# Transformer block pair in float32: turned loads of x, one wide value product, and the w_ada product moved

## The chip, the cores and the metric

The kernel runs on one core of a Trainium2 chip. The metric is the device time of one execution, in microseconds. Before the change it is 3722.73 us, the median of 3 runs (3720.36 to 3723.24).

## The reference

The input x is 2048 tokens by 1024 channels, and everything is float32.

```python
# first block
p = rmsnorm(x, norm1_g) @ w_in          # 2560 columns: u, q, k, v (4 heads x 2 x 64), sq, sk, sv (4 heads x 64)
a = pool_mixer(u)                       # trailing means over 2, 4, 8, 16 tokens, then 64x64 maps
b = diff_attention(q, k, v)             # (softmax(q1 k1) - lam * softmax(q2 k2)) v, causal, headwise norm
c = stick_breaking_attention(sq, sk, sv)  # reverse cumulative sums in log space, causal, headwise norm
x = x + concat(a, b, c) @ w_out
x = x + (silu(rmsnorm(x) @ w_gate) * (rmsnorm(x) @ w_up)) @ w_down   # 2816 hidden columns
x = rmsnorm(x, final_norm_g)
# second block
shift, scale, gate = split(silu(c_2) @ w_ada_2 + b_ada_2)    # w_ada_2: 1024 x 3072, one row of c_2
h = rmsnorm(x) * (1 + scale) + shift
y = concat(gmlp(h @ w_in_2), retention(h @ w_in_2)) @ w_out_2
x = x + gate * rmsnorm(y, g_post_2)
```

## The kernel before

**Precision.** Each large product is made of three TensorE products: both factors are split into a high part (rounded to the float32r kind, written by ScalarE) and a low part (the rest, by VectorE or GpSimd), and high x high, high x low and low x high are summed (`product`, lines 1442, 1443, 1444).

**Tiling.** The 2048 tokens are four chunks of 512. The factor of the tokens lies channel-major in `BIG` (`bigh`, `bigl`: 8 groups of 128 channels x 512 tokens). To get there, a chunk is loaded token-major into `XH`, squared on ScalarE for its norm (`square`), scaled into `XS` (`scale`), turned by TensorE 128 x 128 at a time into PSUM, and split from there by ScalarE and VectorE (`turn_x`, lines 1520, 1735, 2030). The two halves of a chunk (256 tokens) are the two values of `g`. The weights come through `RAW` in halves of 1024 columns, are split by ScalarE and GpSimd into four places of `WF` (`split_w`, lines 1680, 2429), and from chunk 0 on the weights of the later stages are also kept in HBM already split (`keep_w`, `fetch_w`).

**Order of the work.** `order_of_work` writes one list of steps, and each engine's program takes from that list, in order, the steps that are its own. Two generators feed it. `projections` first does the w_in products of all four chunks (ten blocks of 256 columns each: u, q, q, k, k, v, v, q, k, v), then for each chunk w_out, the FFN (33 blocks), the second block's products with its mixers, and w_out_2. `attention` walks all heads of a chunk. At each `yield` of the first generator a digit of `HALF_STEPS` says how many half steps of the second are put in. With the projections of a chunk yielding 41 times, the first 82 digits are zero, so chunk 0's attention begins with the projections of chunk 2. It has to be over before the last block of chunk 3's projections (`yield "att", 0`).

**Value blocks.** A value block is `t_block`: the tokens are the stationary factor and 256 weight columns move (96 products a block). `t_wide` is the same with 512 moving columns, from two weights at once. ScalarE evicts a value unit (`store_v`, line 1750) and its own queue writes it to HBM (`put_v`, lines 1773 and 1781). The last value block of a chunk (the sticks') goes out by 8 transfers a unit.

**The w_ada product.** `ada_steps` runs beside the projections from block 4 of chunk 0 on. SyncE's queue brings w_ada_2 as 24 pieces of 128 x 1024 into two places of `KVF`, and VectorE multiplies each by a column of silu(c) and adds it to `ACC` (lines 2208 and 2211). Then 16 one-column products of TensorE (line 1593; each is two instructions) and two with 512 columns (line 1602) sum over the partitions. These places belong to the attention's keys and values (`kv_first`). `gw_steps`, which turns four 128 x 128 matrices of the gMLP and stores them, follows behind it (`itertools.chain`).

**Stick outputs.** A tile's weighted values stand in PSUM bank 7. `fold_out` sums two parts of them on VectorE (line 2148), and two half steps later (`FB = 2`) `turn_out` turns them into bank 6 (line 1583), which is also the bank in which the attention's probabilities are turned (`turn_p`, line 1550), and `take_turned` reads them from there.

**The end of the mixers.** Each mixer head is written to HBM (`store_yu`) and read again token-major (`load_y2`) after the last retention head has been stored, to be turned for w_out_2.

## Time and profile before

| | |
|---|---|
| median of 3 runs | 3722.73 us |
| the profiled execution | 3722.33 us |
| its span, first to last instruction | 3720.7 us |
| mean granted TensorE clock | 0.989 |
| TensorE products, busy | 3607.2 us (97%) |
| TensorE weight loads, busy | 3106.6 us (83%) |
| VectorE, ScalarE, GpSimd busy | 51%, 45%, 22% |
| moved by DMA | 759.82 MB, mean 204 GB/s |

A product's duration covers its way through the array, and the next one starts long before it ends. What one costs a full TensorE is the distance between two starts, and it is read from the timeline. The granted clock is a share of 2.4 GHz: in a stretch it is 1.0 (2.4 GHz), 0.5 (1.2 GHz), or between them where the level changed within it.

### The profile page before, as it was taken

The numbers are of one execution on the slowest core, as the hardware profiler recorded it, in microseconds if no ns is written. First come the engines' busy times: TensorE is split into PE (matmuls) and PEld (weight loads), VectorE is DVE, ScalarE is ACT, GpSimd is POOL, SyncE is SP. The second block draws the span as 40 slices with busy tenths as digits, with TensorE's granted clock in tenths as the row PEclk, the third lists the DMA queues.
The fourth block names the chain that finished last, engine by engine and source line by source line (L and its number), as shares of the span: only waits on it lengthen the run. The fifth ranks groups of instructions, "written<-read, shape, count | busy, mean of one in ns | idle before, by whom it ended". The sixth has DMA issues, their size and how long they took to land.

```text
span 3720.7 us, 51945 instructions
## 1 busy us (share of the span) xinstructions
PE 3607.2 (97%) x19752; PEld 3106.6 (83%) x19752; DVE 1887.3 (51%) x4056; ACT 1683.5 (45%) x3457; POOL 802.0 (22%) x704
## 2 busy tenths in 40 slices
PE   8999999999999999999999999999999999999998
PEld 7888888888887898888878888888878988888797
DVE  4346564554656665446655555434568752111443
ACT  4334654556655554445644444434456642111322
POOL 3444333554444331100011010110000000000100
PEclk9999999999999999999999999999999999999999
DMA  6877667677776667545454555555454464545454
GB/s 181 259 242 226 201 198 246 236 271 260 265 274 214 208 237 296 187 169 193 165 190 147 181 201 201 178 192 186 143 215 153 142 241 181 196 179 202 173 188 151
DMA packets 328203, 759.82 MB, mean 204 GB/s; under 512 B 53138, under 2 KB 212882, under 8 KB 271635
## 3 DMA queue, kind: packets, MB, share of 16 engines
q1 hardware_dynamic: 266898, 720.83, 55.7%
q10 hardware_dynamic: 61056, 35.67, 3.7%
q8 instruction: 158, 2.59, 0.3%
q14 instruction: 91, 0.74, 0.1%
HBM read 581.00 MB, written 175.39 MB: 203 GB/s over the span
## 4 chain that ended last, share of the span: by engine, by line
PE 87%; DVE 5%; ACT 3%; DMA 2%; ACTq 1%; issue 1%; POOL 0%; SPq 0%; DVEq 0%
PE PS L1442 24%; PE PS L1444 23%; PE PS L1443 23%; PE PS L1550 3%; PE PS L1560 3%; PE PS L1541 2%; PE PS L1542 2%; PE PS L1574 2%; PE PS L1520 1%; DVE BIG L2030 1%; ACTq L1781 1%; ACT BIG L1735 1%; DMA KVF<-in_w_ada 0%; ACTq L1766 0%; POOL WF L2429 0%
## 5 line engine op out<-in xcount | busy, mean ns | idle before, releaser
L1442 PE MATMUL PS<-BIG,WF 128*128 128x512 f32 (+1 forms) x1792 | 684.3, 382 | 7.9 <-DVE BIG L2030 6.5
L1444 PE MATMUL PS<-BIG,WF 128*128 128x512 f32 (+1 forms) x1792 | 673.2, 376 | 0.0
L1443 PE MATMUL PS<-BIG,WF 128*128 128x512 f32 (+1 forms) x1792 | 672.7, 375 | 0.0
L1442 PE MATMUL PS<-WF,BIG 128*128 128x256 f32 (+1 forms) x1888 | 646.6, 342 | 10.1 <-POOL WF L2429 5.1
L2429 POOL TENSOR_TENSOR WF<-RAW,WF 128x512 fp32r<-128x512 f32 x380 | 504.0, 1351 | 640.8 <-ACT WF L1680 640.5
L1444 PE MATMUL PS<-WF,BIG 128*128 128x256 f32 (+1 forms) x1888 | 632.2, 335 | 0.0
L1443 PE MATMUL PS<-WF,BIG 128*128 128x256 f32 (+1 forms) x1888 | 631.6, 335 | 0.0
L1442 PEld LDWEIGHTS PS<-WF,BIG 128*128 128x128 f32 x1888 | 361.0, 191 | 48.7 <-ACT BIG L1724 5.2
L1442 PEld LDWEIGHTS PS<-BIG,WF 128*128 128x128 f32 x1792 | 339.9, 190 | 68.3 <-ACT BIG L1735 4.8
L1444 PEld LDWEIGHTS PS<-BIG,WF 128*128 128x128 f32 x1792 | 339.3, 189 | 62.4
L1443 PEld LDWEIGHTS PS<-WF,BIG 128*128 128x128 f32 x1888 | 361.1, 191 | 36.2 <-issue 1.9
L1444 PEld LDWEIGHTS PS<-WF,BIG 128*128 128x128 f32 x1888 | 360.4, 191 | 36.8
L1443 PEld LDWEIGHTS PS<-BIG,WF 128*128 128x128 f32 x1792 | 339.9, 190 | 58.4 <-issue 0.5
L2456 POOL TENSOR_TENSOR AT<-XS,AT 128x512 fp32r<-128x512 f32 x88 | 114.2, 1298 | 1151.2 <-ACT AT L1852 1151.2
L1789 ACT ACTIVATE PP<-PS,SM 128x512 f32<-128x512 f32 (+3 forms) x320 | 199.3, 623 | 341.3 <-DVE SM L2101 333.6
L2101 DVE TENSOR_REDUCE SM<-PS 128x1 f32<-128x512 f32 (+3 forms) x320 | 193.5, 608 | 160.1 <-PE PS L1542 155.7
L2190 DVE TENSOR_TENSOR XH<-PS,XH 128x512 f32<-128x512 f32 x224 | 150.5, 686 | 204.3 <-PE PS L1444 204.1
L1680 ACT ACTIVATE WF<-RAW 128x1024 fp32r<-128x1024 f32 x190 | 199.3, 1054 | 113.4 <-issue 91.5
L2133 DVE TENSOR_TENSOR PT<-PS,PT 128x512 fp32r<-128x512 f32 (+3 forms) x160 | 97.5, 610 | 276.8 <-ACT PT L1802 275.9
L1442 PE MATMUL PS<-WF,AT 128*128 128x512 f32 x584 | 234.8, 402 | 0.0
L1443 PE MATMUL PS<-WF,AT 128*128 128x512 f32 x584 | 230.7, 395 | 0.0
L1444 PE MATMUL PS<-WF,AT 128*128 128x512 f32 x584 | 230.6, 395 | 0.0
(230 smaller groups left out, 6250.6 us busy)
## 6 DMA issues: line engine op xcount, KB each, us to landing
WF<-scratch_WS SPq DMA_DIRECT2D x264, 1024.0 KB, 5.0
scratch_WS<-WF SPq DMA_DIRECT2D x110, 1024.0 KB, 6.7
W<-scratch_WS SPq DMA_DIRECT2D x66, 1024.0 KB, 5.0
RAW<-in_w_in SPq DMA_DIRECT2D x84, 512.0 KB, 4.7
KV<-scratch_KS SPq DMA_DIRECT2D x60, 512.0 KB, 5.8
QQ<-scratch_QS SPq DMA_DIRECT2D x192, 128.0 KB, 5.0
XH<-in_x SPq DMA_DIRECT2D x32, 512.0 KB, 7.1
scratch_QS<-STG ACTq DMA_DIRECT2D x96, 128.0 KB, 3.8
```

The costliest lines, as they stand in the source:

```text
L1442: pe.matmul(o, Ah, Bh, start=first, stop=False)
L1443: pe.matmul(o, Ah, Bl, start=False, stop=False)
L1444: return pe.matmul(o, Al, Bh, start=False, stop=last)
L1550: m = pe.transpose(PS[6][:, 128 * i:128 * i + 128], src[:, 128 * i:128 * i + 128], ident)
L1560: m = pe.matmul(PS[7][:, 0:128], whole(s)[:, 128 * i:128 * i + 128], vv[:, i, :], start=first and i == 0, stop=last and i == w // 128 - 1, ...
L1680: act.activation(half_of(n)[0], rawp(n), ACT.Copy).then_inc(*inc("w_hi", ("w_hi", n)))
L1789: act.activation(probs(s)[:, 0:w], PS[4 + b][:, 0:w], ACT.Exp, bias=nm, accum_out=sm).then_inc(*inc("p_exp", ("ex", x, r)))
L2101: dve.tensor_reduce(nm, PS[4 + b][:, 0:w], AX, ALU.max, negate=True).then_inc(*inc("row_max", ("mx", x, r)))
L2133: dve.tensor_tensor(lo, PS[6][:, 0:w], hi.bitcast(F32), ALU.subtract).then_inc(*inc("p_lo", ("tl", x, r)))
L2190: dve.tensor_tensor(dst, PS[b][:, :], dst, ALU.add).then_inc(*inc("residual", ("res", u)))
L2429: pool.tensor_tensor(lo, rawp(n)[:, 512 * i:512 * i + 512], hi.bitcast(F32), ALU.subtract).then_inc(*inc("w_lo", ("w_lo", n, i)))
L2456: pool.tensor_tensor(lo, gated(s), hi.bitcast(F32), ALU.subtract).then_inc(*inc("act_lo", ("al", u)))
```

## The change

1. For chunks 1 to 3, x is loaded channel-major from a turned copy in HBM (`x_turned`, an added input) into `XS` (`load_xt`). The token-major copy is still loaded, for the squares, which now go in place. The four columns of 1/rms are spread over the partitions by four transposes of a broadcast column (`spread`), VectorE multiplies by them and by norm1_g (`weigh_x`, 8 instructions of 128 x 512), and `split_x` splits into `BIG` (4 instructions of 512 columns on ScalarE and 4 on VectorE for each half).
2. The first two value blocks of each chunk are one `t_wide` with 512 columns, and `put_v` writes a unit with one transfer where it took two.
3. The w_ada product runs beside the gate and up blocks of chunk 0's FFN, in 48 pieces of 128 x 512 with three places in `XS`, one group of 512 columns after the other. `gw_steps` starts at block 4 of chunk 0. The keys' and values' loads lose their wait (`kv_first`).
4. `turn_out` writes into bank 7 and comes one half step after the fold (`FB = 1`). The next tile's first `pv_sb` waits for `take_turned` in place of `fold_out`, and `fold_out` itself is issued half a step earlier.
5. The last retention head is written straight into the tiles that are turned for w_out_2. `load_y2` is issued behind that head's `ret_out` and reads the other columns only. The splits of these turned tiles are one instruction for two channel groups.
6. The steps around pooling, x loads and squares come one block earlier from chunk 1 on. A chunk's projections yield 49 times, and `HALF_STEPS` is new: 48 zeros, then 1, 2. The sums of the digits over the four chunks' projections were 0, 1, 50, 43 and are 1, 22, 39, 35. The order of the buffers in SBUF differs.

```diff
 def weight_order():
-    return [("w_in", "cols", [(c0, 256)]) for _ in range(NC) for _, c0, _ in blocks_in()] + NC * blocks_chunk()
+    r = []
+    for kind, c0, i in blocks_in():
+        if (kind, i) == ("v", 0):
+            r += wide("w_in", [(c0, 512)])
+        elif (kind, i) != ("v", 1):
+            r.append(("w_in", "cols", [(c0, 256)]))
+    return NC * r + NC * blocks_chunk()
-FB = 2
+FB = 1
...
+        def ada_steps(free):
+            do(("load_ada_rows",))
+            for na in range(50):
+                if na < 48:
+                    do(("load_ada", na, free))
+                if na >= 2:
+                    do(("ada", na - 2))
+                    n, g = (na - 2) // 8, (na - 2) % 8
+                    if g == 7:
+                        b, before = bank.take(("modc", n) if n < 4 else ("gpa", n - 4))
+                        do(("ada_cols", n, b, before) if n < 4 else ("ada_rows", n - 4, b, before))
+                yield
...
-            rd, made = (("n1", c + 1), scaled("n1", c + 1, 0)) if c < NC - 1 else (("y", 0), (("y", 0, 0),))
-            return lambda kps: turn_round(rd, 0, made, rd[0], (("mm", mm["n"] - 2),), kps=kps)
+            if c < NC - 1:
+                return lambda kps: split_x(c + 1, 0, (("mm", mm["n"] - 2),), kps)
+            return lambda kps: turn_round(("y", 0), 0, (("y", 0, 0),), "y", (("mm", mm["n"] - 2),), kps=kps)
...
+            def spread(c, b, before):
+                for g in range(2):
+                    on.wait_ge("rstd", "n1", c, g)
+                for t in range(4):
+                    m = pe.transpose(PS[b][:, 128 * t:128 * t + 128], RSTD[:, t:t + 1].broadcast_to([128, 128]), ident)
...
+            def weigh_x(c, k, b):
+                dve.scalar_tensor_tensor(xt[:, k, :], xt[:, k, :], G1C[:, k:k + 1], PS[b][:, :], ALU.mult,
+                                         ALU.mult).then_inc(*inc("x_weighed", ("xw", c, k)))
+            def split_x(c, g, ks, free):
+                ts = slice(256 * g, 256 * g + 256)
+                dve.tensor_tensor(bigl[:, ks[0]:ks[1] + 1, ts], xt[:, ks[0]:ks[1] + 1, ts], bigh[:, ks[0]:ks[1] + 1, ts].bitcast(F32),
+                                  ALU.subtract).then_inc(*inc("x_lo", ("xl", ("n1", c), g, ks[1])))
...
-                _, o_before = oring.take(("o2" if en == 128 else "of", c, j, qt))
+                _, o_before = oring.take(("o2", c, j, qt))
...
-                    m = pe.transpose(PS[6][:, 128 * r:128 * r + 128], folded(qt)[:, 128 * r:128 * r + 128], ident)
+                    m = pe.transpose(PS[7][:, 128 * r:128 * r + 128], folded(qt)[:, 128 * r:128 * r + 128], ident)
...
+                    if h == 3:
+                        for g in range(2):
+                            do(("load_y2", c, g, tuple(ystores) + (("rc", c, 3), ("rst", c, 3, 4))))
...
+                to = yb4 if h < 3 else og[:, :, 896:1024]
```

## Rows read from the trace of the kernel before

**Rows 1.** The page, its first two parts: TensorE busy, by fortieths, and its clock.

```profile
PE 3607.2 (97%) x19752; PEld 3106.6 (83%) x19752; DVE 1887.3 (51%) x4056; ACT 1683.5 (45%) x3457; POOL 802.0 (22%) x704
PE   8999999999999999999999999999999999999998
```

**Rows 2.** Windows: busy time of each engine, clock, DMA share, GB/s.

```profile
0.00:605.00 605.00, 545.46 (x3287) 487.21 (x3287) 307.69 (x667) 272.96 (x574) 236.41 (x192) 0.96 0.73 220
605.00:1120.00 515.00, 510.74 (x2593) 430.32 (x2592) 291.43 (x571) 310.02 (x637) 246.91 (x208) 1.00 0.74 258
1120.00:3721.00 2601.00, 2551.01 (x13877) 2189.03 (x13875) 1288.21 (x2818) 1100.50 (x2247) 318.65 (x304) 0.99 0.54 190
```

**Rows 3.** Waits of TensorE, 0 to 605 us: total, times, longest.

```profile
PE PS L1520 <- ACT XS L1714: 11.1, 1, 11.1
PE PS L1541 <- DMA QQ<-scratch_QS: 10.6, 2, 9.1
PE PS L1583 <- DVE PT L2133: 8.4, 7, 1.4
PE PS L1442 <- POOL WF L2429: 5.1, 5, 2.1
PE PS L1541 <- ACT PP L1789: 4.4, 2, 4.1
PE PS L1550 <- ACT PP L1824: 2.4, 1, 2.4
PE PS L1541 <- DVE PP L2179: 2.2, 1, 2.2
```

**Rows 4.** Windows inside the projections.

```profile
108.30:150.00 41.70, 38.75 (x234) 34.10 (x233) 18.31 (x30) 20.37 (x35) 17.91 (x12) 1.00 0.97 308
150.00:165.00 15.00, 9.82 (x68) 9.58 (x67) 3.60 (x9) 5.14 (x10) 4.78 (x4) 0.77 0.49 129
240.00:262.00 22.00, 20.51 (x91) 15.95 (x89) 9.11 (x19) 7.27 (x12) 6.69 (x5) 0.84 0.65 219
284.00:300.00 16.00, 6.89 (x40) 6.72 (x39) 3.99 (x12) 3.87 (x12) 2.50 (x2) 0.68 0.99 283
430.00:450.00 20.00, 13.48 (x94) 12.59 (x93) 10.01 (x25) 10.42 (x31) 6.09 (x5) 0.83 0.68 178
```

**Rows 5.** Timeline of TensorE, neighbours: start, duration.

```profile
141.11 0.28 PE L1444 MATMUL PS<-WF,BIG 128*128 128x256 f32 x1
141.23 0.28 PE L1442 MATMUL PS<-WF,BIG 128*128 128x256 f32 x1
...
142.31 1.47 PE L1520 MATMUL PS<-CB,XS 128*128 128x128 f32 x12
143.53 0.36 PE L1442 MATMUL PS<-WF,BIG 128*128 128x256 f32 x1
...
700.14 0.39 PE L1443 MATMUL PS<-BIG,WF 128*128 128x512 f32 x1
700.37 0.39 PE L1444 MATMUL PS<-BIG,WF 128*128 128x512 f32 x1
```

**Rows 6.** Timeline of ScalarE: two value evictions of chunk 0, and its end.

```profile
102.37 0.60 ACT L1750 ACTIVATE STG<-PS 128x512 f32<-128x512 f32 x1 [3.65 <-PE PS L1444]
108.13 0.60 ACT L1750 ACTIVATE STG<-PS 128x512 f32<-128x512 f32 x1 [3.68 <-PE PS L1444]
...
148.21 7.78 ACTq L1781 DMA_DIRECT2D scratch_VS<-STG  x14
```

**Rows 7.** Timeline of TensorE: a half-clock stretch behind a wait.

```profile
294.67 0.45 PE L1541 MATMUL PS<-KV,QQ 128*128 128x128 f32 x1 [9.11 <-DMA QQ<-scratch_QS]
...
298.14 0.41 PE L1443 MATMUL PS<-BIG,WF 128*128 128x256 f32 x1
298.35 0.41 PE L1444 MATMUL PS<-BIG,WF 128*128 128x256 f32 x1
```

**Rows 8.** Waits of VectorE, 60 to 300 us, for w_ada.

```profile
DVE KVF L2211 <- DMA KVF<-in_w_ada: 37.5, 11, 9.5
DVE KVF L2208 <- DMA KVF<-in_w_ada: 15.7, 3, 8.1
```

**Rows 9.** Groups by line and form: busy, mean ns, idle before.

```profile
L2195 DVE TENSOR_TENSOR XS<-PS,XS 128x512 f32<-128x512 f32 x88 | 60.7, 689 | 299.7 <-PE PS L1444 299.7
L2211 DVE SCALAR_TENSOR_TENSOR KVF<-KVF,SM 128x1024 f32<-128x1024 f32 x21 | 30.2, 1437 | 37.5 <-DMA KVF<-in_w_ada 37.5
L2156 DVE TENSOR_REDUCE OB<-PS 128x128 f32<-128x256 f32 x32 | 13.4, 419 | 16.0 <-PE PS L1583 16.0
```

**Rows 10.** Waits of TensorE at w_out_2, from 605 and 1365 us on.

```profile
PE PS L1520 <- DMA GB<-scratch_YS: 2.3, 1, 2.3
...
PE PS L1520 <- DMA GB<-scratch_YS: 2.4, 1, 2.4
```

More of the change, by code:

```diff
@@ L463, in t_mixed @@
                         split_half(True)
-                    if ready and not g and 3 < i < 7:
-                        flush(0, (i - 4,))
+                    if ready and not g and i > 4:
+                        flush(0, (i - 5,))
                     if j == 3:
@@ L506, in projections @@
         big_free = {0: (), 1: ()}
-        ada = itertools.chain(ada_steps(), gw_steps())
+        gw = gw_steps()
         us_all = (("zero", 1),)
-        y_free = {0: (("xp", ("n1", 3), 1, 7),), 1: (("xp", ("n1", 3), 1, 7),)}
+        y_free = {g: tuple(("xl", ("n1", 3), h, 7) for h in range(2)) for g in range(2)}
         def load_y(c, g):
@@ new lines, in next_squares, with next_spread @@
+        def next_squares(c, g):
+            for t in (2 * g, 2 * g + 1):
+                do(("square", "n1", c, t, "xh", "xh", t, (("x", "n1", c, t),)))
+            rstd("proj", ("n1", c, g), 2, 2 * g, 1024, [("sq", "n1", c, t) for t in (2 * g, 2 * g + 1)])
+        def next_spread(c):
+            b, before = bank.take(("xw", c, 7))
+            do(("spread", c, b, before))
+            used_rstd["proj"].append(("sp", c))
+            for k in range(8):
+                do(("weigh_x", c, k, b))
@@ new lines, in at_block @@
+        def at_block(c, n):
+            early = 1 if c else 0
+            if n == 0 and c == 0:
+                do(("constants",))
+            if n == 1:
+                if 0 < c + 1 < NC:
+                    do(("load_xt", c + 1, (("xp", ("n1", 0), 1, 7),) if c == 0 else tuple(("xl", ("n1", c), h, 7) for h in range(2))))
+            if n == 1 - early:
+                do(("pool_load", c, us_all, tuple(("xs" if c == 0 else "sq", "n1", c, t) for t in range(4))))
+            if n in (2 - early, 3 - early):
+                do(("pool_sums", c, n - 2 + early))
+            if n == 4 - early:
+                for f in range(2):
+                    b, before = bank.take(("po", c, f))
+                    do(("pool_mix", c, f, b, before))
+            if n == 5 - early:
+                do(("pool_store", c))
+                pool_stored[c] = (("pst", c),)
+            if n in (5 - early, 6 - early):
+                for t in (2 * (n - 5 + early), 2 * (n - 5 + early) + 1):
+                    do(("load_x", "n1" if c < 3 else "y", (c + 1) % NC, t, (("pst", c), ("pm", c, 1))))
+            if n in (6 - early, 7 - early) and c < 3:
+                next_squares(c + 1, n - 6 + early)
+            if n == 8 - early and c < 3:
+                next_spread(c + 1)
+            if c == 0 and n in (1, 2, 3, 4):
+                do((("load_positions", "angles", "rotary_tables", "store_tables")[n - 1],))
+            return n + 1
@@ L709, in projections, with beside @@
             downs = []
+            ada = ada_steps((("xp", rd2, 1, 7),)) if c == 0 else iter(())
+            def beside(work, ready):
+                for cost in work:
+                    if ready:
+                        next(ada, None)
+                    yield cost
             for kind, g in ffn_order():
@@ L721, in done @@
                             do(("gate", c, held, s, gates[s] + gates[s + 1]))
-                    yield from f_block(w, rd2, g == 0, done, g > 1 and g % 2)
+                    yield from beside(f_block(w, rd2, g == 0, done, g > 1 and g % 2), g > 0)
                 elif kind == "u":
@@ L733, in done @@
                         made[g][f] = (("ah", u), ("al", u))
-                    yield from f_block(w, rd2, False, done, g == NG - 1)
+                    yield from beside(f_block(w, rd2, False, done, g == NG - 1), True)
                     if g == NG - 1:
@@ L1041, in load_ahead @@
                     else:
-                        after = kv_first[i] if what != "q" and i else ()
+                        after = ()
                     slots[uses[i]] = i % n
@@ L1115, in turn_back @@
             def turn_back():
-                _, before = tring.take(("o2", c, j, qt))
-                do(("turn_out", c, j, qt, before))
+                do(("turn_out", c, j, qt, ()))
                 do(("take_turned", c, j, qt, ob_after[j % 2]))
```

341 lines of the change are left out of this document (181 added, 160 removed).

## The prediction

> **What bounds the kernel now.** I read the page first: TensorE is busy 97% of the span, in nearly every fortieth [rows 1]. So only two things can move the end: TensorE work that goes away, and gaps of TensorE. The windows say where the gaps are: of 113 us without a product, 59.5 lie in the first 605 us (605 - 545.5), where only projections and chunk 0's attention run, 4.3 in the following 515 us and 50.0 in the remaining 2601 us [rows 2]. The waits of TensorE in the first stretch name them [rows 3], and short windows show that the clock falls with them: 0.68 to 0.84 in the stretches around the waits, against 1.00 in their neighbour [rows 4]. VectorE, ScalarE and GpSimd are half idle or more, so work moved among them counts only where TensorE waits for it.
>
> The sum is made against the profiled execution, 3722.3 us (span 3720.7, 1.6 us around it), 0.4 us below the median of the runs. A measurement of this kernel tells about 0.2% (7.4 us) from no change.
>
> **Value products.** A unit of 48 products with 256 moving columns comes every 108.13 - 102.37 = 5.76 us [rows 6], 0.120 us a product, as the neighbours at 141.1 show; with 512 columns the distance is 0.23, over a longer run 0.227 (starts 700.14, 700.37) [rows 5]. Two blocks are 4 x 5.76 = 23.04 us a chunk; one wide product is 96 x 0.227 = 21.8. That is -1.25 us a chunk, **-5.0**. Bounds: 0 (if 512 columns cost twice 256) and -5.8 (at 0.225). The halved number of put_v transfers is ScalarE's, under products: 0; without that cover a few tenths of a microsecond each.
>
> The row's 0.120 and 0.227 are 13 ns apart from proportion. The Trainium skill ("TensorE: Matmul & The Clock Gate", section Back-to-back issue gap) gives a gap of N/2.4 + 2.5 ns, so 109 and 216, and by it the merge would save only 384 x 2.6 ns = 1.0 us. The rows disagree with it by 11 ns a product and I use them.
>
> **Turned loads of x.** Removed: 32 transposes a chunk in three chunks, 96. Twelve take 143.53 - 142.31 = 1.22 us [rows 5], 0.102 each: -9.8. Added: 12 in spread, +1.2. Sum **-8.6** (-7 to -10). VectorE gets 8 weigh_x and 8 split_x a chunk of some 0.69 us (the 128 x 512 row, 689 ns [rows 9]), 11 us, in place of two scalings and 16 splits of half that width; ScalarE gets 8 splits for 16 and loses two scalings. They lie beside at least one 11.5 us value block. The spread waits for a norm whose squares are one block back; in chunk 0, where no attention fills in, this may cost 0 to 3 us. In that case the whole of chunk 0's last block is late behind it. I take 0, because the transposes' wait for BIG, of which it takes the place, goes too.
>
> What doesn't go: at the end of a chunk ScalarE's queue issues 14 transfers of the sticks' values in 7.78 us [rows 6], and only then can it split the second half of x. The 15 us behind it have 5.2 us without a product, at clock 0.77 [rows 4]. split_x stands behind the same issues, so I count 0 there (bounds 0 and -7).
>
> **First read of keys and queries.** The first scores wait 9.1 us for the query load [rows 3], and from 294.7 to at least 298.4 us 256-column products start 0.21 apart, which is 1.2 GHz, where 0.12 is 2.4 GHz: about 2 us more [rows 7]. SyncE's queue stood behind the gMLP matrices' store and weight loads. The new order has the first read at the end of chunk 0, without that store ahead of it, but the scores come only one yield later, and the x split of the previous paragraph is late at the same spot, so part of the wait is shared. I take **-7** of 11.1 (bounds 0 and -11.1).
>
> **Start of chunk 3.** 430 to 450 us has 6.5 us without products at clock 0.83 [rows 4], half of it attention's. **-3** (0 to -8).
>
> **Attention beside projections.** Its half steps were 50 and 43 in two chunks and are 22, 39 and 35 in three. Waits of scores and turns for ScalarE's and VectorE's attention work are 4.4 + 2.4 + 2.2 = 9.0 us [rows 3]: **-4** (+6 to -9). For the rest of the list, equally long and with similar digits, I take 0 (+-8).
>
> **Stick outputs.** turn_out waits 8.4 us in 7 cases for the bank of the turned probabilities [rows 3]; this wait goes. New: the fold has one half step where it had two, and the next pv_sb waits for the turn and take_turned (0.42 us [rows 9]). Behind it on TensorE stand the next products of all kinds. With two half steps between tiles this is mostly covered; where digits of 2 and more bring them together it costs up to 1 us in some of the eight tiles of chunk 0. **-6** (-8.4 to +3).
>
> **w_ada.** Removed from the projections: in 108 to 150 us the DMA share is 0.97 and TensorE has 3 us of gaps, and weights that GpSimd has yet to split cost 5.1 us in all [rows 3, 4]: -3. Around the one-column products the clock is 0.84 [rows 4], and they wait once for VectorE: -3. The product's own TensorE work is the same, only moved. Beside the FFN: 48 accumulations at some 0.72 us (half of 1437 ns [rows 9]) on a VectorE that is busy 57% there [rows 2], under products. But six times ada_cols or ada_rows follows directly on the last accumulation of its group, and, counting four yields a block, each time behind the first unit of an up block, just after VectorE's multiply that itself waits for that unit. TensorE then waits 0.69 + 0.72 + some 0.3 of hand-over: 1.7 us, six times, +10. Sum **+4** (-6 to +15). SyncE's queue: a load waits for the accumulation three pieces back; behind it stand weight loads and stores, keys and queries. It is one yield old by then, so it holds the queue no longer than GpSimd's splits do already. DMA share 0.74 at 258 GB/s [rows 2] gets 12.6 MB more over some 300 us, +42 GB/s, below the 308 seen at share 0.97. gw_steps holds SyncE's queue three times for a store's landing inside chunk 0, which can make a weight late by 1 to 2 us each: in the +15.
>
> **Last head direct.** TensorE waits 2.3 and 2.4 us for the read-back [rows 10]. The load is now issued several yields earlier: **-4.7** (0 to -5). The merged splits are covered except there: 0.
>
> Sum: -5.0 - 8.6 - 7 - 3 - 4 - 6 + 4 - 4.7 = -34.3. 3722.3 - 34.3 = **3688 us**.
>
> **Rivals.**
> - Everything falls into place (15%): the chunk starts, the first read and the attention waits at their good ends, and the six w_ada waits covered. -34.3 - 4.1 - 5 - 5 - 10 = -58.4, 3664 us. For it: the gaps in the first 605 us are 59.5 us, so there is room. Against it: 11.1 of them are the start, and the 7.78 us of issues stay.
> - The waits move, only the work counts (13%): -5.0 - 8.6 = -13.6, 3709 us. For it: a list of digits that puts attention in front of chunk 1, at whose start TensorE already waited 5.2 us.
> - The wide product saves nothing (3%): each 512-column product costs 0.24, 3693 us. The distance in rows 5 speaks against it. The skill's rule of the same section would leave 1.0 us, 3692.
> - Slower (8%): w_ada starves VectorE in the FFN. Before, VectorE stood 37.5 + 15.7 = 53.2 us for 24 pieces [rows 8], 2.2 us a piece, and the up multiply and the residuals stand behind the accumulation. There TensorE had slack of other banks; in the FFN it is 99% busy. If half of 2.2 us reached TensorE for each of 48 pieces, +53 would stand against -34: 3741 us. It decides from 34 / 48 = 0.7 us a piece on. Against it: two yields between load and use are some 9 to 11 us, and the DMA share is 0.74 there, not 0.97.
>
> **How the numbers follow.** The forecast has 61%, with a range of its own of 3674 to 3704. Range: 3655 to 3718; it leaves out the slower case, the lower third of the first rival, and the rare sum of all bad bounds. Faster by over 0.2%: forecast, first and third rival, and most of the second, 0.86. Within: 0.07. Slower: 0.07.
>
> **What would show it.** No transposes of XS for chunks 1 to 3's w_in products; first 605 us shorter by 25 to 40 us with some 25 us fewer gaps; a gap of about 5 us still near the start of chunk 1, behind the sticks' value stores; no wait of turn_out for PT; six waits of TensorE for VectorE's accumulation in chunk 0's FFN, of 1 to 2 us; no wait of the last turned tiles for the read-back. The prediction is wrong if gaps in the FFN of chunk 0 grow by over 20 us, if weights come late in chunk 0's projections, or if the new digits open gaps in the later chunks.

## The result and the profile after

The changed kernel takes 3711.56 us (median of 5 runs, 3710.43 to 3712.72), the kernel before 3723.24 us beside it (5 runs, 3720.36 to 3730.68). The medians are 11.7 us apart. The ratio of the runs is 0.9957, 95% interval 0.9946 to 0.9968, which stands for 16.0 us; beside the later experiments the kernel before took 3726.08 to 3728.03 us (medians), so it is the 11.7 that is at the low end. The gain is 12 to 16 us where 34 were forecast: the sign is right, the size a third to a half. Below, differences are those of medians. The profiled execution is 3712.05 us with a span of 3710.3.

The changed kernel's page, its first two parts, to be held against [rows 1]:

```profile
PE 3589.8 (97%) x19284; PEld 3081.8 (83%) x19284; DVE 1907.8 (51%) x4043; ACT 1664.5 (45%) x3393; POOL 807.5 (22%) x704
PE   7899999999999999999999999999999999999999
```

The first two windows of [rows 2], of the changed kernel: length, busy time of TensorE, weight loads, VectorE, ScalarE and GpSimd, clock, DMA share, GB/s:

```profile
0.00:605.00 605.00, 551.22 (x2918) 476.29 (x2919) 304.72 (x667) 273.26 (x584) 248.08 (x205) 0.96 0.72 216
605.00:1120.00 515.00, 488.02 (x2445) 409.17 (x2444) 311.10 (x578) 288.45 (x582) 241.35 (x196) 0.98 0.76 268
```

The second window is the news: 4.3 us without a product have become 27.0, at a clock of 0.98. To price a stage, though, the windows have to end where the work does. I cut both traces at the first product of chunk 0's FFN and at the first product of the second block behind it (found by counting the products). Before:

```profile
0.00:657.70 657.70, 598.06 (x3546) 531.10 (x3546) 336.08 (x729) 301.39 (x637) 262.38 (x216) 0.96 0.73 222
657.70:1133.80 476.10, 470.30 (x2403) 396.59 (x2403) 275.11 (x539) 290.33 (x593) 227.43 (x191) 1.00 0.74 258
1133.80:3720.70 2586.90, 2538.85 (x13808) 2178.86 (x13806) 1276.15 (x2789) 1091.75 (x2228) 312.16 (x298) 0.99 0.54 190
```

And the changed kernel:

```profile
0.00:630.70 630.70, 576.82 (x3041) 497.43 (x3041) 315.77 (x689) 284.97 (x604) 261.19 (x216) 0.96 0.72 219
630.70:1146.70 516.00, 486.88 (x2452) 408.75 (x2451) 321.04 (x601) 293.21 (x598) 236.78 (x194) 0.98 0.76 265
1146.70:3710.30 2563.60, 2526.12 (x13796) 2175.66 (x13794) 1270.95 (x2755) 1086.30 (x2191) 309.55 (x295) 1.00 0.54 191
```

This is the ledger of the change: up to the FFN -27.0 us, in the FFN of chunk 0 +39.9, behind it -23.3, together -10.4 of span. Outside that one FFN the change gained 50.3 us, some 8 of which only moved (below), and the FFN gave 39.9 back. (These are two single profiled executions.) In that stage the time without a product went from 5.8 us (476.1 - 470.3) to 29.1 (516.0 - 486.88), and a mean clock of 0.98 over 516 us stands for some 20 us at the half level. The sums of the w_ada product, which TensorE now does here and not in the projections, are 8.0 us more: the four groups of one-column products take 1.02, 1.02, 1.02 and 1.84 us in the timeline, the two pairs with 512 columns 1.13 and 1.99.

TensorE's waits in that stage (total, times, longest), of the changed kernel:

```profile
PE PS L1664 <- DVE XS L2309: 5.6, 3, 2.5
PE PS L1613 <- ACT PP L1869: 4.4, 3, 3.0
PE PS L1672 <- DVE XS L2309: 3.9, 2, 2.4
PE PS L1622 <- DVE PP L2220: 3.0, 2, 1.7
PE PS L1655 <- DVE PP L2241: 2.8, 1, 2.8
...
PE PS L1632 <- DVE OB L2232: 1.8, 2, 1.5
...
PE PS L1664 <- issue: 1.5, 1, 1.5
```

VectorE's waits for w_ada there, in the same columns:

```profile
DVE XS L2309 <- DMA XS<-in_w_ada: 40.1, 18, 4.8
...
DVE XS L2306 <- DMA XS<-in_w_ada: 12.0, 5, 4.9
```

L2309 and L2306 are the accumulations of w_ada, L1664 and L1672 the sums over the partitions. VectorE stands 52.1 us for pieces of w_ada, as long as before in the projections (53.2 us [rows 8]), but now with the attention's steps and the up multiplies behind it, and a TensorE that has nothing else to do. The lines with PP and OB are the attention's steps on VectorE and ScalarE coming late: 12.0 us in eight waits. The three lines of L1664 and L1672 are the six sums, 11 us. One sum in the timeline (start, duration, engine, and in brackets the wait ahead of it):

```profile
844.14 0.75 DVE L2309 SCALAR_TENSOR_TENSOR XS<-XS,SM 128x512 f32<-128x512 f32 x1 [1.84 <-DMA XS<-in_w_ada]
...
845.45 0.69 DVE L2288 TENSOR_TENSOR XS<-PS,XS 128x512 f32<-128x512 f32 x1 [0.55 <-PE PS L1505]
846.05 1.75 DVE L2309 SCALAR_TENSOR_TENSOR XS<-XS,SM 128x512 f32<-128x512 f32 x1
...
847.95 1.84 PE L1664 MATMUL PS<-SM,XS 128*128 128x1 f32 x8 [2.55 <-DVE XS L2309]
```

The order is the predicted one: multiply of the unit, last accumulation, sum, with TensorE waiting 2.55 us. Around such a place the clock falls:

```profile
840.00:856.00 16.00, 13.45 (x52) 11.00 (x51) 7.29 (x14) 7.67 (x14) 7.89 (x6) 0.79 0.78 280
```

What sets the moment at which a piece is asked for stands in the timeline of SyncE's queue:

```profile
707.43 0.43 SPq L2702 DMA_DIRECT2D XS<-in_w_ada  x1
...
712.75 0.39 SPq L2627 DMA_DIRECT2D RAW<-in_w_gate  x1
713.19 1.10 SPq L2633 DMA_DIRECT2D scratch_WS<-WF  x1
714.33 2.83 SPq L2702 DMA_DIRECT2D XS<-in_w_ada  x3
```

Three pieces that belong to three yields go out together at 714.33, behind a weight load (L2627). The places of the first two of them in `XS` had been free since 703.0 and 708.9 us. In this queue a weight load waits until GpSimd has split an older weight, 165.7 us in 33 loads between 655 and 940 us, and what stands behind it waits too. Of the 23 pieces for which VectorE waited, 21 were loaded into a place that had been used before, and they were issued 0.5 to 39 us (median 5.8) after that place had come free.

TensorE's waits in the changed kernel's projections are these, behind 11.0 us at the start (0 to 630 us):

```profile
PE PS L1613 <- ACT PP L1869: 7.4, 2, 3.8
PE PS L1601 <- DVE XH L2179: 6.6, 2, 4.5
PE PS L1646 <- DVE PT L2226: 6.2, 2, 4.8
PE PS L1503 <- ACT BIG L1815: 6.1, 1, 6.1
PE PS L1613 <- DMA QQ<-scratch_QS: 4.9, 1, 4.9
```

### The profile page after: what moved, and what is told of

Its sections match the earlier page's. It is cut to its first block, busy times and chain, and to the rows that moved or that the text cites. A ratio compares the mean times of both kernels' runs of the same rounds, so it can differ in the third digit from the quotient of the medians.

```text
span 3710.3 us, 50941 instructions
## 1 busy us (share of the span) xinstructions
PE 3589.8 (97%) x19284; PEld 3081.8 (83%) x19284; DVE 1907.8 (51%) x4043; ACT 1664.5 (45%) x3393; POOL 807.5 (22%) x704
## 4 chain that ended last, share of the span: by engine, by line
PE 77%; DVE 5%; DMA 2%; ACT 2%; issue 1%; POOL 1%; SPq 0%; ACTq 0%; DVEq 0%
PE PS L1503 21%; PE PS L1505 21%; PE PS L1504 21%; PE PS L1622 3%; PE PS L1632 2%; PE PS L1613 2%; PE PS L1614 2%; PE PS L1646 2%; DMA XS<-in_w_ada 1%; PE PS L1581 1%; POOL WF L2529 1%; DVE XS L2309 0%; DVE BIG L2109 0%; ACTq L1861 0%; PE PS L1705 0%
## 5 line engine op out<-in xcount | busy, mean ns | idle before, releaser
L2529 POOL TENSOR_TENSOR WF<-RAW,WF 128x512 fp32r<-128x512 f32 x380 | 509.3, 1365 | 620.0 <-ACT WF L1749 620.0
L1503 PE MATMUL PS<-WF,BIG 128*128 128x512 f32 (+1 forms) x1760 | 626.0, 356 | 8.2 <-DVE BIG L2098 4.6
L1505 PE MATMUL PS<-WF,BIG 128*128 128x512 f32 (+1 forms) x1760 | 611.3, 347 | 0.0
L1504 PE MATMUL PS<-WF,BIG 128*128 128x512 f32 (+1 forms) x1760 | 610.3, 347 | 0.0
L1503 PEld LDWEIGHTS PS<-WF,BIG 128*128 128x128 f32 x1760 | 336.4, 191 | 52.3 <-ACT BIG L1799 5.2
L1505 PEld LDWEIGHTS PS<-WF,BIG 128*128 128x128 f32 x1760 | 336.1, 191 | 42.7
L1504 PEld LDWEIGHTS PS<-WF,BIG 128*128 128x128 f32 x1760 | 337.0, 191 | 40.4 <-issue 1.9
L1932 ACT ACTIVATE AT<-XS 128x512 fp32r<-128x512 f32 x88 | 55.6, 632 | 397.9 <-DVE XS L2288 397.9
```

The source lines that it names most:

```text
L1503: pe.matmul(o, Ah, Bh, start=first, stop=False)
L1504: pe.matmul(o, Ah, Bl, start=False, stop=False)
L1505: return pe.matmul(o, Al, Bh, start=False, stop=last)
L2529: pool.tensor_tensor(lo, rawp(n)[:, 512 * i:512 * i + 512], hi.bitcast(F32), ALU.subtract).then_inc(*inc("w_lo", ("w_lo", n, i)))
```

## The experiments

All ratios are to the kernel before, run beside each on the same chip, with 95% intervals. "Changed kernel" is the one of the result. An interval is some 5 us to either side, so two changed kernels that are less than about 6 us apart aren't clearly different by their ratios; where that matters, the windows of the traces are set beside them.

**Where the time of w_ada goes (three kernels, and one of before).** First, only one of eight pieces of each group is loaded and accumulated; the sums on TensorE stay.

```diff
-                if na < 48:
+                if na < 48 and na % 8 == 0:
                     do(("load_ada", na, free))
...
-                    do(("ada", na - 2))
+                    if g == 0:
+                        do(("ada", na - 2))
```

> The changed kernel with only one of the eight pieces of each group of w_ada_2 loaded and accumulated (42 of 48 loads and accumulations left out, so the modulation is wrong); the six sums over partitions stay. If w_ada beside chunk 0's FFN costs only TensorE's six waits for the last accumulation, about 11 us come back: 3700 us. If it also starves VectorE, so that attention's steps reach TensorE late and the clock falls to 1.2 GHz behind the waits, the whole growth of gaps in that FFN comes back (23 us) and half of 20 us at the lower clock: about 3680 us. If the FFN grew for another reason (attention's digits), nothing comes back: 3711 us.

Measured 3683.09 us, ratio 0.9880 [0.9865, 0.9895]. Its window over the FFN of chunk 0:

```profile
633.00:1117.40 484.40, 475.34 (x2452) 402.25 (x2451) 281.99 (x559) 292.62 (x598) 228.39 (x194) 1.00 0.74 259
```

516.0 has become 484.4, with 9.1 us without a product and the full clock. So the loads and accumulations of the other 42 pieces, none of which are TensorE's work, cost the changed kernel 28.5 us. Of the 31.6 us of this window, 20.0 are time without a product (29.1 against 9.1); the clock of 0.98 against 1.00 over 516 us is some 10 more. This is the largest single finding.

Then the full product again, with the sum over the partitions issued at the start of the next yield, not directly behind the last accumulation:

```diff
+                sum_up()
...
-                    if g == 7:
-                        b, before = bank.take(("modc", n) if n < 4 else ("gpa", n - 4))
-                        do(("ada_cols", n, b, before) if n < 4 else ("ada_rows", n - 4, b, before))
+                    if (na - 2) % 8 == 7:
+                        sums.append((na - 2) // 8)
```

> The changed kernel with ada_cols and ada_rows issued one yield after the last accumulation of their group. If the direct wait is the cost: 11 us of waits and the lower clock behind them (up to 8 us) go, 3693 us. If VectorE's own waits for the loads are the larger part, the gaps only move to attention's steps: 3703 to 3711 us.

Measured 3702.89 us, 0.9938 [0.9925, 0.9950]: 8.7 us less than the changed kernel (7 by the ratios), near the 11.0 us that TensorE stood in the six waits; the FFN's window is 508.0 us in place of 516.0. This prices the mechanism that the prediction had. What remains, some 20 us, is something else. The third kernel also moves the load three yields ahead of its accumulation:

```diff
-            for na in range(50):
-                if na < 48:
-                    do(("load_ada", na, free))
-                if na >= 2:
-                    do(("ada", na - 2))
+            for na in range(51):
+                sum_up()
+                if na >= 3:
+                    do(("ada", na - 3))
+                if na < 48:
+                    do(("load_ada", na, free))
```

> As late_sums, and each piece is loaded three yields ahead of its accumulation, not two. If VectorE's 52 us of waits for w_ada pieces hold up attention's steps: 8 to 15 us better than late_sums, about 3685 us. If they are covered: the same as late_sums. A loss is possible if SyncE's queue now stands behind each accumulation.

Measured 3693.88 us, 0.9913 [0.9899, 0.9926], another 9.0 us. VectorE's wait for the pieces in this stage, in place of 52.1 us:

```profile
DVE XS L2316 <- DMA XS<-in_w_ada: 31.3, 14, 6.2
```

So the pieces were late, and the lateness of VectorE, not only the six sums, reached TensorE. It isn't gone at three yields, which are 8.2 us where no attention comes between, for a load that takes up to 9.2 and is issued late behind the weights. More yields help against both, so this run doesn't tell the two apart.

Last, the same reduction in the kernel before, where w_ada stood beside the projections:

```diff
-                if na < 24:
+                if na < 2:
                     do(("load_ada", na // 3, na % 3, na))
-                if na >= 2:
-                    do(("ada", (na - 2) // 3, (na - 2) % 3, na - 2))
+                if na == 2:
+                    do(("load_ada", 0, 2, 2))
+                if 2 <= na < 5:
+                    do(("ada", 0, na - 2, na - 2))
```

> The kernel before with only one of the eight pieces of each group of w_ada_2 loaded and accumulated (21 of 24 left out). This is the relief that the projections could have had from moving w_ada away: forecast 6 us (3 of late weights, 3 of clock and waits), so 3717 us. If w_ada was hidden there: 3723 us. If the full DMA share of 0.97 held the projections up: 3710 us or less.

Measured 3723.14 us, 0.9990 [0.9981, 0.9999]: 3.5 us less than the kernel before beside it (3726.62), and by the interval 0.4 to 7.1. Its window up to the FFN:

```profile
0.00:654.50 654.50, 594.62 (x3545) 527.63 (x3546) 306.90 (x708) 300.87 (x637) 255.09 (x216) 0.97 0.69 206
```

Taking 21 of 24 pieces, and with them most of 53 us of VectorE's waits, out of the projections is worth 3.5 us there; 42 of 48 pieces, with about as long waits, cost 28.5 in the FFN. The move of w_ada is a loss of about 25 us.

**The work taken from TensorE.** Two value blocks of 256 columns in place of the wide one, as before, on the changed kernel:

```diff
-                both = (kind, idx) == ("v", 0)
-                w = wide_weights() if both else next_weights((c, nblk) != (0, 0))
+                both = kind == "v" and idx < 2
+                w = next_weights((c, nblk) != (0, 0))
...
-                    work = t_wide(w, rd, done)
+                    work = t_block([w], rd, [done], None, (range(4), range(4, 8)))
```

> The changed kernel with the first two value blocks of each chunk as two 256-column blocks again, with the same number of yields and the same digits. By the distances of 0.120 and 0.227 us: 5 us slower, 3716.5 us. By a gap in proportion to the columns: 1 us slower, 3712.5 us. If the wide block made weights late (four places of WF at once), narrow is not slower at all.

Measured 3711.71 us, 0.9960 [0.9948, 0.9973]: no difference from 3711.56 that shows. Its window up to the FFN, with 384 more products than the changed kernel's 3041:

```profile
0.00:628.80 628.80, 577.90 (x3425) 515.49 (x3425) 311.19 (x689) 285.01 (x604) 259.43 (x216) 0.97 0.72 220
```

The cheaper product is real. Two neighbours of the changed kernel's wide block start 0.23 us apart, over a longer run 0.227:

```profile
118.33 0.39 PE L1503 MATMUL PS<-BIG,WF 128*128 128x512 f32 x1
118.56 0.39 PE L1504 MATMUL PS<-BIG,WF 128*128 128x512 f32 x1
```

But the stage is 1.9 us shorter without it, at a mean clock of 0.97 against 0.96. The time without a product is 50.9 us (628.8 - 577.9) with the narrow blocks and 53.9 with the wide one: what TensorE no longer does, it mostly waits. That other engines set the end of the stretches in between is my reading of it. The Trainium skill ("TensorE: Matmul & The Clock Gate", section Back-to-back issue gap) would put the merge at 1.0 us, its rule of 216 ns for 512 columns against 227 in these rows; with nothing of the merge seen to arrive, the run can't tell the 1.0 from the 5.0.

Next, the transposes of chunks 1 to 3 done again on TensorE, 96 of them, into a bank that nobody reads:

```diff
+            def turn_again(c, g, ks, b, before):
+                on.wait_ge("xw", c, ks[1])
+                for i, k in enumerate(ks):
+                    for t in range(2):
+                        m = pe.transpose(PS[b][:, 256*i + 128*t:256*i + 128*t + 128],
+                                         xt[:, k, 256*g + 128*t:256*g + 128*t + 128], ident)
```

> The changed kernel with the 96 transposes for chunks 1 to 3 put in again (the same 16 for each half of a chunk, of the weighed turned tile into a bank that nobody reads). By the 0.102 us of a transpose: 10 us slower, 3721 us. If TensorE waits at these places anyway, as the wide block's run suggests: 0 to 4 us slower.

Measured 3715.99 us, 0.9971 [0.9961, 0.9982]: 4.4 us for 9.8 us of work, with intervals that overlap the changed kernel's. Its two windows, up to the FFN and the FFN of chunk 0:

```profile
0.00:630.40 630.40, 584.43 (x3137) 505.53 (x3137) 316.49 (x689) 284.95 (x605) 260.56 (x216) 0.97 0.72 219
630.40:1153.20 522.80, 487.75 (x2453) 409.09 (x2451) 325.35 (x607) 298.66 (x607) 241.38 (x199) 0.98 0.76 264
```

The stage that holds the 96 added products is as long as without them (630.4 and 630.7): the time without a product went from 53.9 to 46.0 us. What is longer is the next stage, by 6.8 us, where nothing was added.

**The digits and the bank of the stick outputs.** The old digits of the projections (49 yields a chunk, a 0 put before each of the 8 value digits; sums 0, 1, 50, 43 in place of 1, 22, 39, 35), and the new ones from there on:

```diff
-HALF_STEPS = (
-    "000000000000000000000000000000000000000000000000120011012000..."
+HALF_STEPS = (
+    "000000000000000000000000000000000000000000000000000000000000..."
```

> The changed kernel with the digits of before in the projections (no attention in chunks 0 and 1, then 50 and 43 half steps; a zero put in at each added yield of the wide block), the new digits behind them. If spreading chunk 0's attention over three chunks is what shortened the projections: 10 us or more slower, over 3721 us. If the waits only moved from chunks 2 and 3 to the start of chunk 1 (4.9 us for the query load, 6.1 us for x): within 4 us of 3711 us.

Measured 3921.02 us, 1.0521 [1.0506, 1.0535]. And the stick outputs back in bank 6, two half steps behind the fold, digits as changed:

```diff
-FB = 1
+FB = 2
...
-                _, o_before = oring.take(("o2", c, j, qt))
+                _, o_before = oring.take(("o2" if en == 128 else "of", c, j, qt))
...
-                do(("turn_out", c, j, qt, ()))
+                _, before = tring.take(("o2", c, j, qt))
+                do(("turn_out", c, j, qt, before))
...
-                    m = pe.transpose(PS[7][:, 128 * r:128 * r + 128], folded(qt)[:, 128 * r:128 * r + 128], ident)
+                    m = pe.transpose(PS[6][:, 128 * r:128 * r + 128], folded(qt)[:, 128 * r:128 * r + 128], ident)
```

> The changed kernel with the sticks' outputs turned into bank 6 again, two half steps behind the fold. If the own bank saved its 8.4 us of waits (forecast 6): 3717 us or more. If the wait existed only because 50 half steps were packed into one chunk: no difference, 3711 us.

Measured 3932.68 us, 1.0546 [1.0532, 1.0561]. Both are some 200 us above the changed kernel, far too much for either part's waits. The largest waits of the second, over the whole span, lie in the attention:

```profile
PE PS L1656 <- DVE PT L2227: 33.7, 16, 4.9
PE PS L1647 <- DVE PP L2242: 28.8, 13, 5.8
```

One thing both kernels share is that the list of half steps is out of place. With the old digits 94 half steps fall into the projections and not 97, so the later ones run three behind the list that was made for 97. And `FB` sets how many half steps a chunk's attention has, 88, 155, 221 and 286 before and 87, 153, 219 and 284 after, so a digit string fits one count only. I tested the displacement by itself, with one more step that does nothing at the end of each chunk's attention, so that the attention is one place late in chunk 1, two in chunk 2 and three in chunk 3:

```diff
+            yield 0.8
```

> The changed kernel with one empty half step at the end of each chunk's attention, and nothing else: every later half step of the attention falls one place further on in the list of digits (one place in chunk 1, two in chunk 2, three in chunk 3). If the 200 us of the two runs with other digits came from half steps that no longer meet the products they were counted for: 50 to 200 us slower. If they came from the packed projections and from the shared bank: no difference, 3711 us.

Measured 3846.40 us, 1.0321 [1.0307, 1.0335]: 134.8 us for steps with no instruction in them. The FFN of chunk 0 took 556.8 us. TensorE's largest waits, whole span:

```profile
PE PS L1647 <- DVE PT L2227: 22.6, 11, 4.9
PE PS L1623 <- DVE PP L2221: 21.4, 10, 4.5
```

The same line in the kernel before:

> The kernel before with one empty half step at the end of each chunk's attention. If every list of digits is fitted to the half steps it was made with: over 50 us slower, as in the changed kernel (135 us). If only the changed kernel's own list is that sensitive: within 20 us of 3723 us.

Measured 3895.32 us, 1.0448 [1.0433, 1.0463]: +168.9 us. So both strings are fitted to their step counts, and each kernel loses 3 to 4.5% when they shift by one place a chunk. With the place held right (the steps beyond 87, 153, 219, 284 are taken out of the empty ones at a chunk's end), the part of the bank and `FB` can be seen:

```diff
+                if extra and not soon[0]:
+                    soon.popleft()
+                    extra -= 1
```

> The changed kernel with the sticks' outputs turned into bank 6 two half steps behind the fold again, but with the drain at a chunk's end shortened so that each chunk's attention has its 87, 153, 219 and 284 half steps as in the changed kernel. If the displaced half steps were the cost: near the forecast for the bank alone, 3717 to 3730 us. If the shared bank itself costs: 3800 us or more again.

Measured 3761.92 us, 1.0098 [1.0083, 1.0114], 50.4 us above the changed kernel. One of its largest waits:

```profile
PE PS L1660 <- DVE PT L2231: 27.1, 13, 4.9
```

L1660 is `turn_out`, again waiting for bank 6. In the other direction, own bank and `FB = 1` alone in the kernel before, with its steps kept in place by empty ones:

```diff
-FB = 2
+FB = 1
...
-                do(("turn_out", c, j, qt, before))
+                do(("turn_out", c, j, qt, ()))
...
-                    m = pe.transpose(PS[6][:, 128 * r:128 * r + 128], folded(qt)[:, 128 * r:128 * r + 128], ident)
+                    m = pe.transpose(PS[7][:, 128 * r:128 * r + 128], folded(qt)[:, 128 * r:128 * r + 128], ident)
...
+            for _ in range(1 if c == 0 else 2):
+                yield 0.8
```

> The kernel before with the sticks' outputs turned into bank 7 one half step behind the fold, the number of half steps of each chunk kept by empty ones in the drain. If the own bank takes TensorE's 8.4 us of waits in 7 cases and costs no new ones (forecast 6): 3717 us. If the gain appears only with digits made for it: 3723 us or slower.

Measured 3752.02 us, 1.0069 [1.0055, 1.0083], 25.6 us slower than before. Its largest attention waits, whole span:

```profile
PE PS L1584 <- DVE PP L2149: 16.6, 11, 4.1
...
PE PS L1575 <- DVE PT L2134: 7.2, 5, 2.3
```

The wait for the bank is gone, and `turn_out` now waits 16.6 us for the fold that stands one half step ahead of it. With the old digits the own bank and `FB = 1` are a loss, with the new ones their removal is a loss: bank, `FB` and digits are one part. The bank with `FB` left at 2 was not tried.

**Two places in the projections.** The gMLP matrices' steps back to the chunks from 1 on, and the position tables one block later:

```diff
-                    if nblk >= 1 and (c, nblk) >= (0, 4) and not (both and i % 2):
+                    if nblk >= 1 and c >= 1 and not (both and i % 2):
```

> The changed kernel with the gMLP matrices' steps begun in chunk 1 and not in chunk 0. In chunk 0 TensorE waits 3.1 us for the first of them, right behind the pooling waits, and 17 us run at 1.2 GHz where before it was 10. If these steps cause it: 3 us of wait and about 3 us of clock come back, 3705 us. If they delay the first key and query loads of chunk 1 in turn, as they did before: no gain, 3711 us or more.

```diff
-            if c == 0 and n in (1, 2, 3, 4):
+            if c == 0 and n in (2, 3, 4, 5):
```

> The changed kernel with the four steps of the rotary tables one block later in chunk 0, so that VectorE does the angles behind the pooling sums of the second half. TensorE's 6.6 us of waits for the pooling and the clock behind them: if the angles' 11 us on VectorE cause them, 5 to 9 us come back, 3704 us. If the pooling itself is the chain, nothing: 3711 us.

Measured 3707.53 us, 0.9951 [0.9939, 0.9964], and 3711.59 us, 0.9962 [0.9950, 0.9975]. The first gains 4.0 us, with intervals that overlap the changed kernel's; the second nothing. In the changed kernel and in the one with the gMLP steps later, chunk 0's projections and the rest up to the FFN are, first the changed one:

```profile
0.00:148.30 148.30, 125.12 (x632) 106.53 (x633) 55.81 (x117) 59.22 (x92) 56.29 (x48) 0.94 0.69 203
148.30:630.70 482.40, 451.69 (x2410) 390.89 (x2409) 259.97 (x573) 225.75 (x513) 204.90 (x169) 0.96 0.73 224
```

```profile
0.00:141.80 141.80, 122.24 (x628) 104.87 (x629) 54.71 (x113) 59.33 (x92) 56.47 (x48) 0.96 0.71 209
141.80:626.90 485.10, 452.12 (x2415) 390.52 (x2414) 262.32 (x577) 225.50 (x514) 204.45 (x169) 0.98 0.72 224
```

Chunk 0 gives 6.5 us back, of which 2.7 are lost again before the FFN.

**A version from the findings.** Late sums, three yields between load and use, and the gMLP steps later, all on the changed kernel:

> The changed kernel with w_ada's sums one yield late, its pieces loaded three yields ahead, and the gMLP matrices' steps begun in chunk 1. If the two repairs, 18 us and 4 us alone, add up because they lie in different stages: 3690 us.

Measured 3693.31 us, 0.9906 [0.9893, 0.9919], no better than without the gMLP part (3693.88). With the pieces also spread out, two yields in three advancing the product:

```diff
-                        next(ada, None)
+                        turn_of[0] += 1
+                        if turn_of[0] % 3:
+                            next(ada, None)
```

> As far_gw, with w_ada's steps at two of three yields of the gate and up blocks, so that a load has 4 or 5 yields to land. If VectorE's remaining 31 us of waits for the pieces are what is left of the price (11 us against the run with 42 of 48 pieces left out): 5 to 10 us better than far_gw, 3680 to 3685 us. If the accumulations' own time on VectorE is left: no better.

Measured 3684.66 us, 0.9884 [0.9871, 0.9896]: 26.9 us under the changed kernel and 1.6 us above the one that leaves most of w_ada out. It is the fastest full kernel here. VectorE's wait for pieces in the FFN:

```profile
DVE XS L2319 <- DMA XS<-in_w_ada: 9.9, 3, 6.3
```

52.1 us, 31.3 us and 9.9 us of this wait go with 3711.6, 3693.9 and 3684.7 us; the sums' part is in the first step, the gMLP part in the last. All 48 accumulations are still VectorE's work here, so it was the waits for the pieces and not this work that cost the time.

## Why the prediction was right in its sign and wrong in its size

**What bounds the kernel: right.** TensorE's work and its gaps are all that moved the end. But I then added up terms of TensorE's work as if each microsecond taken away came off the end. In the projections that isn't seen. The measured time lies beside the 3709 us of the rival "the waits move, only the work counts", but not for its reason: half of that work or less arrived, and the waits didn't only move, they fell in all stages but one and grew there.

**Value products: -5.0 forecast, 0 measured,** with the intervals wide enough for a few microseconds. The distance of 0.227 us stands in the trace. That the stage shortens by it was not argued, and doesn't show. The rival "the wide product saves nothing" had the outcome for another reason, a product at 0.24 us, which the rows refute.

**Turned x: -8.6 forecast, about -4 measured** (4.4 us for putting the 96 transposes back, where 9.8 were forecast; the spread and the new VectorE work were not tried alone). The transposes of the chunks are gone, but TensorE stands before the w_in product of chunk 1 as before, for the first half of a split that is queued behind ScalarE's stores. The changed kernel's row:

```profile
168.82 0.55 PE L1503 MATMUL PS<-BIG,WF 128*128 128x256 f32 x1 [6.06 <-ACT BIG L1815]
```

And the row of ScalarE's queue ahead of that split:

```profile
148.49 15.96 ACTq L1861 DMA_DIRECT2D scratch_VS<-STG  x16
```

A gap of about 5 us was forecast, from issues that took 7.78 us for 14 [rows 6]; here 16 take 15.96 us. By this gap the saved work should have been doubted: where TensorE waits for another engine's queue, work ahead of the wait can be free. That this is why only half of it arrived is argued, not shown.

**w_ada: +4 forecast, about +25 measured.** This is the step that failed: the term is 21 us too small. (Of the 34.3 us, 22.6 are missing; the two terms above promised 9.6 too much, and the terms below together, by subtraction, 8.0 too little.) The sums' own TensorE work is neutral, being moved. The rest: the relief in the projections was put at 6 and measured 3.5, with an interval of 0.4 to 7.1 that doesn't refute it. The six waits of a sum behind its last accumulation were put at 1.7 us each, +10; they were 1.49, 1.53, 1.53, 2.55, 1.44 and 2.42 us, 11.0 in all, and moving them away gave 8.7. The failing sentence is the one against the slower rival: "two yields between load and use are some 9 to 11 us". I had taken a yield of the FFN as a unit of 24 products, 5.4 us. A unit has two yields, so one is 12 products of 0.227 us [rows 5], 2.7 us, and two are 5.4 us where no attention comes between. With the attention they are more on average, as VectorE's timeline shows, where L2306 is the first piece of each group of eight:

```profile
715.13 0.49 DVE L2306 TENSOR_SCALAR XS<-XS,SM 128x512 f32<-128x512 f32 x1 [4.94 <-DMA XS<-in_w_ada]
...
748.41 0.49 DVE L2306 TENSOR_SCALAR XS<-XS,SM 128x512 f32<-128x512 f32 x1 [1.73 <-DMA XS<-in_w_ada]
```

33.3 us for eight yields, 4.2 us each, 8.3 for two. A piece took 5.2 to 9.2 us to land, median 7.1, though it has half the bytes of before, whose pieces took 4.3 to 9.6, median 7.1 as well: halving the piece doubled their number and left the lead of each, in yields, unchanged.

The lead in yields is only half of the step. The prediction looked at SyncE's queue for what w_ada's loads would hold up ("it holds the queue no longer than GpSimd's splits do already") and not for what the splits would do to them: the loads stand behind weight loads that wait for GpSimd, and were issued a median 5.8 us after their place was free. The piece used at 715.13 was issued at 707.43, though its place had been free since 689.7; it landed when it was used, and VectorE had stood 4.94 us for it. How the lateness divides between the short lead and the held queue is not shown.

Of the 28.5 us the six waits, which the sum had, are 8.7. The other 19.8 are 0.5 us for each of the 42 pieces. The slower rival had taken 1.1, and would have decided from 0.7 on. It had the mechanism and its place right and the size at about double; the term belonged in the sum with a price, not only among the rivals.

The rule of the last paragraph of the prediction ("wrong if gaps in the FFN of chunk 0 grow by over 20 us") is met: they grew by 23.3.

**Stick outputs: -6 forecast, no value of its own.** The wait for bank 6 is gone, as forecast. I sized it as a part that could be had by itself. Alone, with `FB = 1`, it costs +25.6 in the kernel before, its undoing costs +50.4 in the changed one. "This is mostly covered" (the fold one half step ahead) was judged by the typical distance between tiles and is untrue for the old digits, where `turn_out` waits 16.6 us for the fold.

**First read, chunk 3, attention, stick outputs, last head: -24.7 together forecast, about -32 measured** as what is left: -11.7 - 25 + 4 = -32.7 with the value products at 0. The parts can't be told apart by these runs, since the digits fit one list of steps only. Three are seen in the trace. The scores wait 4.9 us for query loads in the projections, where they waited 10.6:

```profile
157.34 0.45 PE L1613 MATMUL PS<-KV,QQ 128*128 128x128 f32 x1 [4.94 <-DMA QQ<-scratch_QS]
```

And the last turned tiles, which stood 2.3 and 2.4 us for their read-back [rows 10], don't wait for it any more. The third went the other way: the waits for the attention's work on other engines, 9.0 us, which were to shrink by 4, are 13.6 us in the changed kernel's projections, 7.4 of the scores for ScalarE (L1613) and 6.2 of the sticks' weighted values for VectorE's split of the turned probabilities (L1646).

Where the gain lies was missed: of the stages behind chunk 0's FFN only 4.7 us were expected and 23.3 came. Time without a product fell there from 48.1 to 37.5 us, 4.6 of it the read-back and 4.3 the transposes' wait for ScalarE's scaled tiles (6.5 to 2.2 us in the listing of waits). The other 12.7 us are time with a product, at a mean clock of 0.99 before and 1.00 after. The gain is the same in every kernel whose steps are in place: 2563.4 to 2566.1 us behind the FFN with the new digits, 2586.9 and 2588.3 before. "For the rest of the list I take 0 (+-8)" was too low and too narrow for a list whose displacement by one place a chunk is worth over 130 us.

**What stays open.** Why the later stages gained 23.3 us beyond the read-back, whether from `FB`, the digits or the merged splits. `turn_out`'s wait for the shared bank isn't it: all 8.4 us of it lay in the first 605 us [rows 3]. Why single added or removed works in the projections come out as other amounts in the next stage (+6.8 us behind the added transposes). Whether the gMLP steps matter: 4.0 us alone, 0 beside the far loads.

## What to carry to other kernels

Price a moved load by its landing time against the shortest time between issue and use, with the digits or other fill at zero, look at what stands ahead of it in the queue that issues it, and count what else waits behind the engine that uses it: waits that cost little beside a stage with gaps (3.5 us) cost several times as much beside a full TensorE (28.5 us). Work taken off the bound engine may not count where the next wait ends on another engine's queue. And an interleaving list that was fitted by hand to a number of steps is one part with everything that changes that number: shift it by one empty step first to see what it is worth.

## What the runs showed of the hardware

- The landing time of a load here doesn't follow its size: 512 KB and 256 KB pieces of the same matrix both have a median of 7.1 us, at DMA shares of 0.73 and 0.76.
- Loads on SyncE's queue are issued in the list's order: w_ada's pieces, with a free place, stood behind weight loads that waited for GpSimd (165.7 us in 33 loads), three of them going out together at 714.33 us.
- The granted clock fell around waits of only 2.4 to 2.6 us: 0.79 in the 16 us around the sum at 847.95 and 0.83 in the 10 us around the one at 939.63, where the one-column products follow the wait. With the pieces left out the whole stage ran at 1.00. In the windows of the two kernels about a third of the difference is the clock (some 10 of 31.6 us).
- Of single places in the projections the clock shows the same: 22 us in chunk 0 at 0.61, in which TensorE waits 4.46 us for the pooling, 2.22 for a weight and 3.15 at the first gMLP step, and the 22 us around chunk 1's start at 0.69:

```profile
76.00:98.00 22.00, 12.23 (x35) 9.36 (x36) 8.87 (x15) 9.87 (x11) 9.92 (x8) 0.61 0.75 217
150.00:172.00 22.00, 10.98 (x62) 10.65 (x63) 7.31 (x12) 5.15 (x12) 4.76 (x4) 0.69 0.93 282
```
